# Two-layer hybrid decoder trunk on one core: states staged whole, partial results combined in PSUM, sums of squares tile by tile, decay spread over four chunks

**Profiler page.** The page is one execution under the profiler, slowest core; times in us unless marked ns, Lnnn a source line. Parts: engine busy times, 40 slices in busy tenths (PEclk is TensorE's granted clock), DMA queues, the critical chain, the costliest instruction groups (busy, mean ns, idle before and its releaser), DMA issues.

```text
span 1579.3 us, 24550 instructions
## 1 busy us (share of the span) xinstructions
PE 1422.0 (90%) x9748; PEld 1347.2 (85%) x9748; DVE 1047.2 (66%) x1465; ACT 787.5 (50%) x940; POOL 543.4 (34%) x225
## 2 busy tenths in 40 slices
PE   5799888987999999969986998859999999999996
PEld 2798878887888889969886988749999999999995
DVE  2689977493211111069999558467988898898886
ACT  2545643535333333354563353526666766676672
POOL 0555456454455556536564745220000000000000
PEclk8899998998999999989999999869999999999998
DMA  9766395434777754354339433426888878888880
GB/s 372 184 257 214 94 95 176 136 109 158 264 274 275 280 174 147 120 112 151 113 118 111 149 96 119 166 104 257 312 310 311 339 289 302 329 309 308 309 317 34
DMA packets 103774, 327.45 MB, mean 207 GB/s; under 512 B 58000, under 2 KB 59408, under 8 KB 86416
## 3 DMA queue, kind: packets, MB, share of 16 engines
q1 hardware_dynamic: 103696, 326.37, 62.6%
HBM read 322.52 MB, written 3.82 MB: 207 GB/s over the span
## 4 chain that ended last, share of the span: by engine, by line
PE 76%; DVE 14%; ACT 4%; POOL 2%; DMA 2%; issue 1%; DVEq 0%; SPq 0%; ACTq 0%
PE ps L497 13%; PE ps L498 12%; PE ps L499 12%; PE ps L698 6%; PE ps L700 6%; PE ps L699 6%; PE ps L726 3%; PE ps L522 3%; PE ps L728 3%; PE ps L727 3%; PE ps L663 2%; PE ps L538 2%; POOL wlo L467 2%; DMA raw<-in_stream 2%; PE ps L530 1%; DVE ps L1141 1%
## 5 line engine op out<-in xcount | busy, mean ns | idle before, releaser
L467 POOL TENSOR_TENSOR wlo<-raw,whi 128x1024 fp32r<-128x1024 f32 x210 | 533.6, 2545 | 427.2 <-ACT whi L760 427.2
L497 PE MATMUL ps<-xn_hi,whi 128*128 128x320 f32 x1248 | 401.4, 322 | 49.1 <-DVE xn_lo L1034 41.4
L498 PE MATMUL ps<-xn_lo,whi 128*128 128x320 f32 x1248 | 391.5, 314 | 0.0
L499 PE MATMUL ps<-xn_hi,wlo 128*128 128x320 f32 x1248 | 391.1, 313 | 0.0
L1034 DVE TENSOR_TENSOR mlo<-mraw,mhi 128x2816 fp32r<-128x2816 f32 x108 | 332.6, 3087 | 31.9 <-ACT mhi L964 31.6
L497 PEld LDWEIGHTS ps<-xn_hi,whi 128*128 128x128 f32 x1248 | 240.0, 192 | 70.0 <-issue 40.6
L964 ACT ACTIVATE mhi<-mraw 128x2816 fp32r<-128x2816 f32 x108 | 275.8, 2555 | 31.6 <-PE ps L700 31.6
L760 ACT ACTIVATE whi<-raw 128x1024 fp32r<-128x1024 f32 x210 | 220.6, 1052 | 84.0 <-PE ps L499 47.2
L498 PEld LDWEIGHTS ps<-xn_lo,whi 128*128 128x128 f32 x1248 | 240.0, 192 | 1.4
L499 PEld LDWEIGHTS ps<-xn_hi,wlo 128*128 128x128 f32 x1248 | 239.7, 192 | 0.0
L1141 DVE SCALAR_TENSOR_TENSOR ps<-win,cols,ps 128x320 f32<-128x320 f32 x464 | 224.0, 546 | 2.0
(11 more groups left out here) (218 smaller groups left out, 2171.4 us busy)
## 6 DMA issues: line engine op xcount, KB each, us to landing
mraw<-in_moe SPq DMA_DIRECT2D x108, 1408.0 KB, 7.0
raw<-in_stream SPq DMA_DIRECT2D x210, 512.0 KB, 3.7
ada<-in_ada SPq DMA_DIRECT2D x24, 2048.0 KB, 8.3
out_cc<-upad SPq DMA_DIRECT2D x18, 120.0 KB, 13.6
wrg<-in_wrg SPq DMA_DIRECT2D x2, 1024.0 KB, 15.7
upad<-in_cc SPq DMA_DIRECT2D x16, 120.0 KB, 3.3
x<-in_x SPq DMA_DIRECT2D x1, 1280.0 KB, 8.0
out_y<-bb SPq DMA_DIRECT2D x8, 160.0 KB, 1.9
```

The lines of the kernel that those rows point to most:

```text
L467: e.tensor_tensor(wlo[:, n % RR, :], raw[:, n % RR, :], whi[:, n % HR, :].bitcast(F32), ALU.subtract).then_inc(lo_ready, 1)
L497: e.matmul(out, w[0], x2[0], start=start, stop=False)
L498: e.matmul(out, w[0], x2[1], start=False, stop=False)
L499: return e.matmul(out, w[1], x2[0], start=False, stop=stop)
```

**Old kernel.**

| | us |
|---|---|
| median of 3 runs | 1578.36 (1573.98 to 1583.43) |
| profiled execution, its own time | 1581.09 |
| its span, first to last instruction | 1579.3 |
| mean granted PE clock | 0.949 of full |
| PE busy in the span | 1422.0 |
| DVE, ACT, POOL busy | 1047.2, 787.5, 543.4 |

**Computes.**

```
hn   = rmsnorm(x) * (1 + sc1) + sh1
proj = hn @ w_in                           # 6 x 1024 columns: xr yr ga gb gate_a gate_b
xc   = causal_conv4(xr);  hseq = rg_lru(xc)  # a = exp(-8 r softplus(-lam)), b = sqrt(1 - a^2) * (i * xc)
ya   = (gelu(yr) * hseq) @ w_branch_a
u    = ga * sigmoid(gb);  v = causal_conv31(u)
yb   = silu(layernorm(v)) @ w_branch_b + b_branch_b
m    = sigmoid(gate_a) * ya + sigmoid(gate_b) * yb
x    = x + (1 + g1) * (m @ w_out)
x    = x + (1 + g2) * f(rmsnorm(x) * (1 + sc2) + sh2)    # layer 0: dense SwiGLU, layer 1: 8 experts, top 2
```

**Change tried.**

- **States.** The old states come with two DMAs a layer into the whole tiles `stg_rc` and `stg_cc`, in layer 1 already ahead of gate and up. ACT copies them into `xrw` and `upad` (`take_states`) ahead of the modulation. The new convolution state is gathered by POOL into `cclast` (`keep_states`, 240 and 1920 columns, in POOL's program between the lows of chunks 55 and 56) and goes out with one DMA ahead of the weights of chunk 64.
- **PSUM.** Odd chunks of ga/gb and of gate/up, and all of bb, wo and dn, are no longer copied to `tmp`: DVE computes on the bank itself. For bb and for gate/up the sum is written back into the bank, ACT takes its high part from there, DVE the rest. The semaphores `evac_act` and `evac_dve` with a table (`TAKEN`) replace one count.
- **Sums of squares.** The eight sums of the norm behind wo, and of that behind dn, stand among the last chunks.
- **LayerNorm.** The sum over v starts behind chunk 47, the centring and the squares go tile by tile, the sum of squares stands behind chunk 50 and the root and silu behind 51. The product gy*sga moves ahead of them. `ones` holds 1/1024, `one` 1.
- **Decay.** Two tiles behind each of chunks 23 to 26. ACT computes a*a as an exponential of its own (`sp16`), so DVE has two operations in place of three. yr is copied; one gelu on all of `gy` stands behind the square root.

The diff, cut to its core:

```diff
@@ SP @@
             def states(l):
-                for i in range(NT):
-                    e.dma_start(xrw[:, i, :].rearrange("p (b t) -> p b t", t=XR_W)[:, NSEG - NB:, 0:PR],
-                                rc_d[l, :, i]).then_inc(rc_in, 16)
-                    e.dma_start(upad[:, i, PC + TP:].rearrange("p (b t) -> p b t", b=NB)[:, :, 0:PC],
-                                cc_d[l, :, i]).then_inc(rc_in, 16)
+                e.dma_start(stg_rc[:], rc_d[l]).then_inc(rc_in, 16)
+                e.dma_start(stg_cc[:], cc_d[l]).then_inc(rc_in, 16)
+            def store_cc(l):
+                e.wait_ge(cc_kept, 2 * l + 2)
+                e.dma_start(cc_o[l], cclast[:]).then_inc(out_done, 16)
@@ POOL @@
+            def keep_states(l):
+                e.wait_ge(conv_x, conv_count(l + 1, 0, 0))
+                e.wait_ge(conv_y, conv_count(l + 1, 0, 0))
...
+                e.tensor_copy(cclast[:, :, 0, :], upad[:, :, TP:TP + PC]).then_inc(cc_kept, 1)
+                e.tensor_copy(cclast[:, :, 1:, :], upad[:, :, PC + TP:].rearrange(
+                    "p i (b t) -> p i b t", b=NB)[:, :, :, TS:]).then_inc(cc_kept, 1)
+            lows(0, st0["bb"])
+            keep_states(0)
+            lows(st0["bb"], C_LAYER[1] + HR)
@@ PE @@
-                    if n == st["gb"] + 1:
+                    if n == st["ba"] + 7:
                         e.wait_ge(rg_sig, 2 * NT * (l + 1))
...
+                        for i in range(NT - 2):
+                            e.wait_ge(conv_sem(i), conv_count(l, i, KC))
+                            stat(v, i, ps[5])
...
+                    if n == st["gb"] + 2:
+                        for i in range(NT):
+                            e.wait_ge(ln_sq, NT * l + i + 1)
+                            stat(th, i, ps[6])
+                    if n >= st["wo"] + 2:
+                        norm(2 * l + 1, n - st["wo"] - 2, n - st["wo"] - 1)
-                norm(2 * l + 1)
+                norm(2 * l + 1, NT - 2, NT)
-                    e.wait_ge(evac_done, st["dn"])
+                    e.wait_ge(*taken(DN - 2))
+                    e.wait_ge(*taken(DN - 1))
@@ ACT @@
+            def high_of_sum(n, buf, i, count):
+                e.wait_ge(sum_ready, count)
+                e.activation(buf[:, i, :], bank(n)[:, 0:T], ACT.Copy).then_inc(sum_hi, 1)
+            def take_states(l):
+                e.wait_ge(rc_in, 16 * 2 * (l + 1))
+                e.activation(xrw[:].rearrange("p i (s t) -> p i s t", t=XR_W)[:, :, NSEG - NB:, 0:PR], stg_rc[:], ACT.Copy)
+                e.activation(upad[:, :, PC + TP:].rearrange("p i (b t) -> p i b t", b=NB)[:, :, :, 0:PC], stg_cc[:],
+                             ACT.Copy)
             def decays(l, a, b):
                 for i in range(a, b):
                     e.activation(th[:, i, :], ab[:, i, :], ACT.Tanh, scale=sp8[:, l, i:i + 1])
+                    e.activation(sga[:, i, :], ab[:, i, :], ACT.Exp, scale=sp16[:, l, i:i + 1])
...
-                        to_rows(n, gy, p - 24, ACT.Gelu_apprx_tanh)
+                        to_rows(n, gy, p - 24, ACT.Copy)
...
+                    if 23 <= p < 27:
...
+                        decays(l, 2 * p - 46, 2 * p - 44)
                     if n == st["ga"] - 1:
                         e.wait_ge(rg_sq, l + 1)
                         e.activation(th[:], th[:], ACT.Sqrt, scale=-1.0).then_inc(rg_root, 1)
+                        e.wait_ge(*taken(st["yr"] + NT - 1))
+                        e.activation(gy[:], gy[:], ACT.Gelu_apprx_tanh).then_inc(gelu_ready, 1)
-                    if n == st["gb"] + 4:
+                    if n == st["gb"] + 3:
                         e.wait_ge(stat_done, 4 * l + 3)
@@ DVE @@
                 def make_u(i):
...
-                    e.tensor_tensor(pr, tmp[:, s, 0:TP], tmp[:, s + 1, 0:TP], ALU.mult)
+                    e.tensor_tensor(pr, tmp[:, s, 0:TP], bank(n)[:, 0:TP], ALU.mult)
                 def decay():
                     e.wait_ge(rg_exp, l + 1)
+                    e.scalar_tensor_tensor(out=flat(th), in0=flat(sga), scalar=1.0, in1=flat(th), op0=ALU.add,
+                                           op1=ALU.mult).then_inc(rg_sq, 1)
                     link(e.tensor_tensor(flat(bb), flat(bb), flat(xc), ALU.mult))
-                    link(e.tensor_tensor(flat(xc), flat(ab), flat(ab), ALU.mult))
-                    e.scalar_tensor_tensor(out=flat(th), in0=flat(xc), scalar=1.0, in1=flat(th), op0=ALU.add,
-                                           op1=ALU.mult).then_inc(rg_sq, 1)
...
+                for i in range(NT):
+                    n = st["bb"] + i
+                    part = bank(n)[:, 0:T]
...
+                    link(e.scalar_tensor_tensor(out=part, in0=part, scalar=col("bbb", l, i), in1=sgb[:, i, :],
+                                                op0=ALU.add, op1=ALU.mult))
+                    e.tensor_tensor(part, part, gy[:, i, :], ALU.add).then_inc(sum_ready, 1)
+                    if i:
+                        sum_low(n - 1, i - 1)
+                sum_low(n, NT - 1)
```

More of the change, by code:

```diff
@@ L324, in nth, with by_dve, taken, taken_down @@
             return n if n < C_LAYER[1] else n - NF + NT
-        def evacuated(n):
-            return nth(n) + 1
+        def by_dve(n):
+            if n >= DN - 2 * NF and n < DN:
+                return (n - DN) % 2 == 1
+            p = n if n < DN else n - C_LAYER[1]
+            return (p < 6 or 14 <= p < 24) and p % 2 == 1 or 56 <= p < 72
+        TAKEN, in_act, in_dve = [], 0, 0
+        for n in range(NCHUNK):
+            if DN <= n < C_LAYER[1]:
+                if n - DN >= NT:
+                    continue
+                in_dve += 1
+                TAKEN.append((evac_dve, in_dve))
+            elif by_dve(n):
+                in_dve += 1
+                TAKEN.append((evac_dve, in_dve))
+            else:
+                in_act += 1
+                TAKEN.append((evac_act, in_act))
+        def taken(n):
+            return TAKEN[nth(n)]
+        def taken_down(m):
+            return TAKEN[DN + m]
         def bank(n):
             return ps[nth(n) % BANKS]
-        T_BASE = (0, 16 + 8 + 8 + 2 * NF + NT)
-        T_GU = 32
-        STORES = 16 * (3 + NT)
+        STORES = 16 * 3
+        SUMS = (0, NT + NF)
         def conv_sem(i):
@@ L532, in turn, with stat, norm @@
                 mm.then_inc(ada_turned, 1)
-            def stat(buf, waits):
-                for i in range(NT):
-                    if i in waits:
-                        e.wait_ge(*waits[i])
-                    mm = e.matmul(ps[5][:, 0:T], ones[:], buf[:, i, :], start=i == 0, stop=i == NT - 1)
-                mm.then_inc(stat_done, 1)
-            def norm(n):
-                stat(ab, {i: (sq_ready, NT * n + i + 1) for i in range(NT)})
+            def stat(buf, i, into):
+                mm = e.matmul(into[:, 0:T], ones[:], buf[:, i, :], start=i == 0, stop=i == NT - 1)
+                if i == NT - 1:
+                    mm.then_inc(stat_done, 1)
+            def norm(n, i0, i1):
+                for i in range(i0, i1):
+                    e.wait_ge(sq_ready, NT * n + i + 1)
+                    stat(ab, i, ps[0] if n == 2 else ps[5])
             def gates(l, n):
@@ L557, in _ @@
             e.wait_ge(csil_ready, 1)
-            norm(0)
+            norm(0, 0, NT)
             for s in range(NA):
@@ L580, in _ @@
                     else:
-                        chunk(n, xs, (lambda k: (m_ready, NT * l + k + 1)) if n == st["wo"] else None)
+                        chunk(n, xs, (lambda k: taken(st["bb"] + k)) if n == st["wo"] else None)
                     p = n - c0
@@ L742, in _ @@
             expert(last, False)
-            norm(4)
+            norm(4, 0, NT)
         @block.scalar
@@ L946, in _ @@
                         high(n)
[L947 to L955 removed]
+                    for m in range(NT - 1):
+                        square(2, m)
             def mhigh(b, q):
```

236 lines of the change are left out of this document (122 added, 114 removed).

**Estimate beforehand.** PE was taken as the bound, busy 1422.0 of 1579.3 us, so only its waits and slow stretches could yield. Terms A to F sum to -25.4: 1555.7 from the profiled 1581.09, 1553 for the median, range 1528 to 1570.

**After the run.** Faster: a run takes 1.6% less time than it did.

The changed kernel takes **1552.93 us** in the median of 4 runs (1547.38 to 1556.46), the kernel before 1579.21 in runs beside it: a ratio of 0.984 with a 95% interval of 0.9816 to 0.9864, so faster by 1.6%. The forecast was 1553 us. The sum came out; not all its terms did, and one came out for a reason that was partly wrong.

What follows compares the result with a forecast made beforehand.

Steps and rivals of the forecast that it cites:

- A: End of chunk 31 to end of chunk 40: the state stores leave SP's path ahead of ba's weights; -18.8 us.
- 34.6 us are lost: Both layers' loss from chunk 31's end to chunk 40's, 16.6 + 18.0, put down to stores holding back ba's weights.
- the gelu's stall: At chunk 35, ACT's gelu bunch and DVE's scan delay the low: stall 5.9 plus 2.0 slower PE, 7.9 a layer.
- The rival that the stores are not what ba waits for: Lows around the scan are late too, so removing the stores gains 0 there; 1572 us, chance 0.04.
- B: End of chunk 23 to end of chunk 31: spreading the decay over chunks leaves 3.3 us a layer lost; -8.3 us.
- a lag of 0.7 a chunk: ACT, with six decay operations behind each of four chunks, falls 2.8 behind by chunk 27, near its slack of 3.1.
- C: LayerNorm, chunks 52 to 56: root and silu delay chunk 55 by 4.8, POOL's state copies add 2.7; +7.0 us.
- all of it counts: POOL's state copies between lows 55 and 56, priced at 2.7 us, counted in full because POOL is already late.
- D: Start of wo: DVE works on PSUM and no longer has to catch up, leaving 0.5 a layer lost; -11.2 us.
- the slower rival: POOL also holds DVE on PSUM operands other than the taps' form, so bb tiles cost 5.87; 1591 us, chance 0.04.
- E: Norm behind wo: sums among chunks 66 to 71 cost 3.4, the tail shortens; +1.7 a layer, +3.4 us.
- F: The rest: dn's start +1.2, the norm behind dn +1.0, the state copies and loads +0.3; +2.5 us.

Runs made afterwards that it cites:

- run 1: The kernel before with only the new convolution state gathered by POOL and stored with one DMA ahead of chunk 64's weights: 1567.93 us, ratio 0.9936.
- run 2: The changed kernel with yr's gelu taken by tile in the evacuations of chunks 27 to 31, leaving only the root behind chunk 31: 1557.50 us, ratio 0.9874.
- run 8: The changed kernel with all eight tiles of the decay behind chunk 23 again, a*a still an exponential of its own: 1554.65 us (one execution).
- run 9: The changed kernel with bb's sum in SBUF (ring tmp) instead of the bank, so its addition and split read only SBUF: 1552.28 us, ratio 0.9843.
- Run 7: The changed kernel with the eight sums of the norm behind wo all behind chunk 71 again, in both layers: 1548.44 us (one execution).

**Why the prediction was right, and where it was not.**

- **A, size right (-17.9 for -18.8), reason partly wrong.** The step that failed is "34.6 us are lost", all put down to the stores, with the gelu's stall as a separate cost. The stores alone gave 13.4 (run 1). Behind them stood DVE's chain root, scan, q, stretched by lows, which keeps 8.9 us a layer of the 14.9 and 16.2 lost at chunk 40. The stall of 7.9 forecast (9.0 and 7.7 measured, of which 3.0 and 1.7 are the slower clock that was put at 2.0) keeps lows away while the scan runs, and so takes 8.0 us out of that chain. Remove the stall and the same loss returns at chunk 40 (run 2). The rival that the stores are not what ba waits for was wrong as well: two waits stood one behind the other, the second worth more than half of the first, and no case of the prediction had that. That the sum of A came out is luck in this sense: the forecast charged the stall as a loss, and did not know that the stall also paid for the chain.
- **B, mis-sized: -3.2 for -8.3.** Spreading is worth 8.5 (run 8); the third operation on each tile, some 5 us by the difference there, was seen as a lag of 0.7 a chunk and then not charged. The lag shows as a wait of PE for low 30, of 3.3 us in layer 0 and 3.6 in layer 1.
- **C, mis-sized: +3.5 for +7.0.** PE's wait at chunk 55 of layer 0 is 5.31 where 4.8 was worked out, with 2.1 of slower clock behind it (1.5). The loss before was 12.0 in both layers, not 11.0. The copies, 2.56, were priced well (2.7), but "all of it counts" was wrong, and that outweighs the other differences:

```profile
303.29 0.64 PE L551 MATMUL ps<-xn_hi,whi 128*128 128x320 f32 x1 [5.31 <-POOL wlo L505]
```

```profile
303.30:307.00 3.70, 3.70 (x14) 0.50 0.00 0
```

```profile
303.19 0.65 POOL L518 COPY cclast<-upad 128x240 f32<-128x240 f32 x1
303.78 1.91 POOL L519 COPY cclast<-upad 128x1920 f32<-128x1920 f32 x1
305.65 7.37 POOL L505 TENSOR_TENSOR wlo<-raw,whi 128x1024 fp32r<-128x1024 f32 x3
```

2.56 us of copies and 2.5 of low 56 end at 308.1, while PE, at half clock until 307 at least (the row of 303.30), needs until 308.6 for chunk 55. T55 to T57 is bare.
- **D, right, and larger: -14.5 for -11.2.** The prediction had left out chunk 64 to 65, which ran slowly behind the old wait (1.1 and 1.5 over bare), and kept 0.5 a layer that is not there. DVE's operations on the bank take what the taps do, 0.48 to 0.56, though a low runs beside all three, which rules the slower rival out (the taps alone showed less than the prediction took from them, since POOL is busy for 543.4 of 1579.3 us and not all the time); the operand's share of the gain is smaller than the prediction implied (run 9):

```profile
315.99 0.56 DVE L1313 SCALAR_TENSOR_TENSOR ps<-ps,cols,sgb 128x320 f32<-128x320 f32 x1 [2.36 <-PE ps L553]
316.58 0.50 DVE L1315 TENSOR_TENSOR ps<-ps,gy 128x320 f32<-128x320 f32 x1
316.99 0.48 DVE L1101 TENSOR_TENSOR xn_lo<-ps,xn_hi 128x320 fp32r<-128x320 f32 x1
```

```profile
315.12 2.41 POOL L505 TENSOR_TENSOR wlo<-raw,whi 128x1024 fp32r<-128x1024 f32 x1 [2.10 <-ACT whi L825]
```

- **E, right in layer 0, larger in layer 1.** 2.70 more among wo's chunks (five single sums), one more behind T71. In layer 0 the root comes 3.5 us behind T71 instead of 5.1, and T71 to the end of the first chunk of gate and up is 1.06 shorter, so 1.6 are lost (1.7). In layer 1 the way from T71 to the end of the span is as long as before, 572.3, so all 2.7 are. Run 7 took it back.
- **F, not to be told from nothing:** dn's first chunk +1.1 (1.2), the rest of dn +2.2 and the start +1.0, but the way from dn to T23 of layer 1 is 2.6 us shorter, which the prediction had not counted. The start differs by up to 5.9 us between executions with the same instructions (71.1 to 77.0), the rest of dn by 2.7, so the 1.6 that F comes to say little.
- **The table loads** are rows 204.49 and 205.78 above: the load ends at 205.77 and the gelu starts 0.01 later. The drain of 1.38 us that the Trainium skill, "ScalarE: Activation LUTs", section "What ACT_TABLE_LOAD costs", adds is not seen here either, so the measurement decides, and the 8.2 us that the rule would have added did not come.

Errors of +5.1 in B and of -3.5 and -3.3 in C and D cancelled within 2 us. That the forecast's 1553 was met to the microsecond is luck: of that cancelling, of A's stall, and of executions that differ by more than that (1547.38 to 1556.46).

**What to carry to other kernels.**

Before a long wait is credited to what ended it, follow the input that would have ended it next, and ask how the engines on that path run once the first obstacle is gone: here the lows that PE had lacked, once their weights came, held the cast and the `q_lo` of the chain that PE needed. Where two engines hold each other, an idle stretch of one may be paying for the other, so a stall is a cost only if removing it leaves the later stages where they are. Check a moved instruction against every wait of its new neighbours, a buffer's release among them.

**What the runs showed that was not expected.**

- A 64-column product of DVE takes 0.29 us alone and 2.38 beside lows, as long as the low itself; so a small two-input operation that meets a low costs about as much there as one on 320 columns (2.66). The Trainium skill, "SBUF — State Buffer", section "Who interferes with whom", says that a DVE instruction with two SBUF inputs contends with a GpSimd instruction that reads SBUF, and that the order of issue decides who blocks. The rows of runs 1 and 9 agree, in both directions: five lows take 19.46 us around the scan, where three alone take 7.16, and a low holds a product.
- PE still ran at 1.2 GHz 5.5 us after a wait of 6.0 had ended, in run 7 only until some 3 us after the same wait. That makes a wait dearer, and by an amount that changes from execution to execution (9.0 us for 6.0 in the one, 7.5 in the other). At chunk 55 the slow stretch also gave POOL the time for its copies.
